# One pass over x with two K/V units beside it, four behind it, and three smaller moves in a hybrid attention block

**Profiler page.** One profiled execution on the slowest core, in us unless ns is written; L12 is line 12 of the kernel. 1 busy time (PEld: TensorE's weight loads), 2 busy tenths in 40 slices (PEclk: granted clock), 3 DMA queues, 4 the chain that ended last, 5 costly groups with the idle time before them and its releaser, 6 DMA issues.

```text
span 298.9 us, 4091 instructions; the slowest of 8 cores (289.9 to 298.9 us)
## 1 busy us (share of the span) xinstructions
PE 272.2 (91%) x1465; PEld 228.1 (76%) x1465; DVE 218.4 (73%) x303; ACT 180.6 (60%) x288; POOL 99.7 (33%) x73
## 2 busy tenths in 40 slices
PE   3998499999999999999389989979999999999990
PEld 3888289999988956557278878758888888888980
DVE  2899989412383086784567874999999999988934
ACT  5888323133005455865176686879887878886833
POOL 0869999319500955566809300000000000000000
PEclk9999969999999979999959999999999999999997
DMA  6984114795599694846592992688999999999402
GB/s 157 314 278 117 36 35 104 210 274 135 160 263 309 152 289 180 205 129 176 170 272 78 280 296 105 193 243 261 281 335 329 331 322 340 315 324 339 184 1 70
DMA packets 23644, 64.23 MB, mean 215 GB/s; under 512 B 3525, under 2 KB 6341, under 8 KB 23624
## 3 DMA queue, kind: packets, MB, share of 16 engines
q1 hardware_dynamic: 23184, 63.44, 70.1%
q10 hardware_dynamic: 440, 0.54, 0.6%
HBM read 60.81 MB, written 0.52 MB: 205 GB/s over the span
## 4 chain that ended last, share of the span: by engine, by line
PE 76%; DVE 11%; DMA 4%; issue 3%; ACT 2%; SPq 1%; ACTq 1%; DVEq 0%
PE psum L961 18%; PE psum L963 17%; PE psum L962 17%; PE psum L1088 5%; DVE xBlo L1386 4%; PE psum L1142 4%; PE psum L1198 3%; PE psum L1063 3%; DMA raw<-w_s 2%; PE psum L1213 2%; PE psum L1214 2%; DMA halo_low<-halo_in 2%; PE psum L1222 2%; DVE rstd L1392 2%; SPq L499 1%
## 5 line engine op out<-in xcount | busy, mean ns | idle before, releaser
L699 ACT ACTIVATE rhi<-raw 128x1024 fp32r<-128x1024 f32 (+1 forms) x83 | 84.9, 1050 | 32.8 <-PE psum L963 30.5
L1366 DVE TENSOR_TENSOR rlo<-raw,rhi 128x1024 fp32r<-128x1024 f32 x70 | 82.5, 1221 | 3.8 <-ACT rhi L699 2.1
L593 POOL TENSOR_TENSOR rlo<-raw,rhi 128x1024 fp32r<-128x1024 f32 (+1 forms) x21 | 49.6, 2375 | 44.3 <-ACT rhi L699 32.8
L961 PE MATMUL psum<-rhi,vhi 128*128 128x512 f32 (+1 forms) x96 | 36.4, 380 | 1.3 <-issue 1.3
L963 PE MATMUL psum<-rhi,vlo 128*128 128x512 f32 (+1 forms) x96 | 35.8, 372 | 0.0
L962 PE MATMUL psum<-rlo,vhi 128*128 128x512 f32 (+1 forms) x96 | 35.7, 372 | 0.0
L1626 DVE TENSOR_TENSOR ptlo<-psum,pthi 128x512 fp32r<-128x512 f32 (+1 forms) x28 | 18.8, 687 | 9.8 <-ACT pthi L857 9.4
L961 PE MATMUL psum<-xBhi,wshi 128*128 128x320 f32 x64 | 21.1, 329 | 5.3 <-DVE xBlo L1386 5.3
L857 ACT ACTIVATE pthi<-psum 128x512 fp32r<-128x512 f32 (+1 forms) x28 | 16.3, 606 | 14.4 <-PE psum L1198 8.0
L961 PEld LDWEIGHTS psum<-rhi,vhi 128*128 128x128 f32 x96 | 18.1, 188 | 5.0 <-ACT vhi L905 2.1
L1413 DVE TENSOR_TENSOR tmp<-psum,rstd 128x640 f32<-128x640 f32 (+1 forms) x10 | 6.9, 710 | 20.5 <-PE psum L963 20.5
(11 more groups left out here) (239 smaller groups left out, 634.5 us busy)
## 6 DMA issues: line engine op xcount, KB each, us to landing
raw<-w_gate SPq DMA_DIRECT2D x22, 512.0 KB, 12.4
raw<-w_up SPq DMA_DIRECT2D x22, 512.0 KB, 12.3
raw<-w_d SPq DMA_DIRECT2D x22, 512.0 KB, 18.1
raw<-w SPq DMA_DIRECT2D x8, 512.0 KB, 6.9
raw<-w_o SPq DMA_DIRECT2D x8, 512.0 KB, 6.0
raw<-x_b SPq DMA_DIRECT2D x8, 320.0 KB, 4.7
raw<-w_s SPq DMA_DIRECT2D x8, 256.0 KB, 6.0
raw<-w_q SPq DMA_DIRECT2D x4, 512.0 KB, 6.6
```

What stands on the lines that cost most here:

```text
L593: pool.tensor_tensor(dst, raw_of(p, n), as_f32(hi), ALU.subtract).then_inc(lo_pool, 1)
L699: act.activation(dst, raw_of(p, n), ACT.Copy).then_inc(w_hi, 1)
L961: pe.matmul(out, s_hi, m_hi_, start=start, stop=False)
L1366: dve.tensor_tensor(dst, raw_of(p, n), as_f32(hi), ALU.subtract).then_inc(lo_dve, 1)
```

**Timings so far.**

| what | value |
|---|---|
| time before, median of 3 | 301.92 us (300.49 to 301.95) |
| profiled execution: its own time | 300.76 us |
| its span, slowest core (core 4) | 298.9 us |
| spans of the eight cores | 289.9 to 298.9 us |
| mean granted TensorE clock, median of die 0 and of die 1 | 0.981, 0.964 |
| PE busy | 272.2 us (91%) |
| DVE busy | 218.4 us (73%) |
| ACT busy | 180.6 us (60%) |
| POOL busy | 99.7 us (33%) |
| DMA | 64.23 MB, mean 215 GB/s |

**Reference program.**

```python
def reference(x, ...):
    u = _rmsnorm(x, norm1_g)
    cb, cc, ch, q, kc, vc, ksl, vsl, kw, vw, g = split(u @ w_in)   # 512 x4, 128 x6, 24 columns
    conv_out = cb * causal_conv3(cc * ch, conv_w)
    # 8 heads of 64, 2 K/V heads: compressed, selected and window (512) branches, merged by sigmoid(g)
    #   compressed: blocks of 32 tokens of kc/vc, stride 16, + position, gelu(blk @ w1) @ w2
    nsa_out = _nsa(q, kc, vc, ksl, vsl, kw, vw, sigmoid(g), ...)
    h = x + concat(_rmsnorm(conv_out), _rmsnorm(nsa_out)) @ w_out
    u2 = _rmsnorm(h, norm2_g)
    h = h + (silu(u2 @ w_gate) * (u2 @ w_up)) @ w_down
    return _rmsnorm(h, norm_f_g)
```

**Modification.**

- x is loaded and split in one pass over all 1,024 tokens. Two units (kc, vc) are projected beside it, in step with the tiles of x; ks, vs (1,024 tokens) and kw, vw (640 tokens) follow. There are six units in place of ten.
- All remainders of the K/V weights of this pass ("ws") and all sums of squares are made on VectorE. GpSimd does neither.
- The inverse root is taken per token in a column form [128, 8]; a product of ones with a diagonal matrix spreads it over the partitions.
- kc and vc go to their stacks in 8 transfers in place of 16, and the stacks lie where the projection weights lie; q's high parts wait for both block tensors.
- The remainders of q's weights are made on VectorE, and the piece of the gates' weights is loaded behind the compression's weights.
- The second shift of u is issued behind the third high part of the probabilities, and its wait for u_ok goes with it.

The core of the diff; renames, places in memory and the new start of the first tile are left out:

```diff
 RAWS = []
 for _k in range(KD):
-    RAWS += [("xA", _k), ("ws", _k)]
-RAWS += [("xB", _k) for _k in range(KD)]
+    RAWS += [("ws", _k), ("x", _k)]
 EARLY = len(RAWS)
-RAWS += [("ww", _k) for _k in range(KD)]
+RAWS += [("ww", _j) for _j in range(2)]
 _first_conv = pieces_of("cc")[0]
-RAWS += [("r", _r) for _r in range(_first_conv)]
+RAWS += [("r", _r) for _r in pieces_of("q")]
 RAWS += [("w1", _j) for _j in range(8)]
+RAWS += [("r", _r) for _r in pieces_of("g")]
 RAWS += [("r", _r) for _r in range(_first_conv, len(RP))]
 
 LATE = pieces_of("o10")[0]
 ...
-    return p == ("ws", 0) or p[0] == "r" and p[1] >= LATE
+    return p[0] == "ws" or p[0] == "r" and (p[1] >= LATE or RP[p[1]][0] == "q")
 ...
-KV = [("ks", "A"), ("vs", "A"), ("kc", "A"), ("vc", "A"),
-      ("ks", "B"), ("kc", "B"), ("vc", "B"), ("vs", "B"), ("kw", "B"), ("vw", "B")]
+KV = ["kc", "vc", "ks", "vs", "kw", "vw"]
 KV_AT = {u: i for i, u in enumerate(KV)}
-KV_COL = {"ks": 0, "vs": 1, "kc": 2, "vc": 3, "kw": 0, "vw": 1}
-KV_BANK = {("ks", "A"): 0, ("vs", "A"): 1, ("kc", "A"): 2, ("vc", "A"): 3,
-           ("ks", "B"): 4, ("kc", "B"): 0, ("vc", "B"): 2, ("vs", "B"): 4, ("kw", "B"): 0, ("vw", "B"): 2}
-K_UNITS = [("ks", "A"), ("ks", "B"), ("kw", "B")]
-V_UNITS = [("vs", "A"), ("vs", "B"), ("vw", "B")]
-TMPS = 4
+KV_COL = {"kc": 0, "vc": 1, "ks": 2, "vs": 3, "kw": 0, "vw": 1}
+KV_BANK = {"kc": 0, "vc": 2, "ks": 4, "vs": 6, "kw": 0, "vw": 2}
+K_UNITS = ["ks", "kw"]
+V_UNITS = ["vs", "vw"]
+TMP_OF = {"kc": 0, "vc": 1, "ks": 2, "vs": 3, "kw": 2, "vw": 3}
 ...
+SHIFT_AT = 2
 ...
-        sq = at("sq", kib(R_DIST), [P, 2, NB_TOK])
+        sq = [at("sq0", kib(R_DIST), [P, SEQ]), at("sq1", kib(R_VS, 4), [P, SEQ])]
+        sums = at("sums", kib(R_VS), [P, SEQ])
+        diag = at("diag", kib(R_VS, 4), [P, SEQ // P, P])
 ...
+        def tokens(unit):
+            return (NA, NB_TOK) if unit in ("kw", "vw") else (0, SEQ)
 ...
+                if n == 0:
+
+                    sp.wait_ge(kv_mm, KV_AT["vc"] + 1)
                 for g in range(NKV):
-                    src = tmp[HD * g:HD * (g + 1), KV_AT[unit] % TMPS, :]
-                    if unit[1] == "A" and n == 0 and g == 0:
-
-                        sp.wait_ge(kv_mm, KV_AT[("vc", "A")] + 1)
-                    sp.dma_start(kcs[0:HD, n, g, t0:t0 + tn], src[:, 0:tn]).then_inc(arrived, 16)
-                    sp.dma_start(kcs[HD:P, n, g, t0 - 1 + skip:t0 - 1 + tn], src[:, skip:tn]).then_inc(arrived, 16)
+                    src = tmp[HD * g:HD * (g + 1), TMP_OF[unit], :]
+                    sp.dma_start(kcs[n][0:HD, g, :], src).then_inc(kc_out[n], 16)
+                    sp.dma_start(kcs[n][HD:P, g, 0:SEQ - 1], src[:, 1:SEQ]).then_inc(kc_out[n], 16)
 ...
-            for k in range(KD):
-                load(("ww", k))
-            stack_kc(("kc", "A"))
-            stack_kc(("vc", "A"))
-            for r in pieces_of("q"):
+            for j in range(2):
+                load(("ww", j))
+            for r in pieces_of("q")[:2]:
                 load(("r", r))
-            stack_kc(("kc", "B"))
-            stack_kc(("vc", "B"))
+            stack_kc(0)
+            stack_kc(1)
+            for r in pieces_of("q")[2:]:
+                load(("r", r))
+            for j in range(8):
+                load(("w1", j))
             load(("r", pieces_of("g")[0]))
-            for j in range(3):
-                load(("w1", j))
-            for j in range(3, 8):
-                load(("w1", j))
             for r in pieces_of("cc"):
                 load(("r", r))
 
 ...
-                        act.wait_ge(kv_mm, KV_AT[("vs", "B")] + 1)
+                        act.wait_ge(b_raw, 2)
+                        if k >= 2:
+                            act.wait_ge(kv_mm, KV_AT[("ks", "vs")[k - 2]] + 1)
 ...
+            def x_split(k):
+
+                p = ("x", k)
+                scale = g1[:, k:k + 1]
+                if k == 0:
+                    act.wait_ge(x0_in, 16)
+                    act.activation(xhi[:, k, 0:HALF], raw_of(p, HALF), ACT.Copy, scale=scale).then_inc(x_hi, 1)
+                    hi(("ws", k))
+                    act.wait_ge(raw_in[RAW_SLOT[p]], RAW_COUNT[p])
+                    act.activation(xhi[:, k, HALF:SEQ], raw_of(p, SEQ)[:, HALF:SEQ], ACT.Copy, scale=scale)\
+                        .then_inc(x_hi, 1)
+                    act.activation(sums[:, :], raw_of(p, SEQ), ACT.Square).then_inc(x_sq, 1)
+                    return
                 act.wait_ge(raw_in[RAW_SLOT[p]], RAW_COUNT[p])
-                dst = (xAhi if part == "A" else xBhi)[:, k, :]
-                act.activation(dst, raw_of(p, tn), ACT.Copy, scale=g1[:, k:k + 1]).then_inc(x_hi, 1)
-                if part == "A":
-                    hi(("ws", k))
-                if k == 0:
-                    act.activation(rstd[:, t0:t0 + tn], raw_of(p, tn), ACT.Square).then_inc(x_sq, 1)
-                else:
-                    m = (KD - 1) * (part == "B") + k - 1
-                    if m >= 2:
-                        act.wait_ge(x_acc, m - 1)
-                    act.activation(sq[:, m % 2, 0:tn], raw_of(p, tn), ACT.Square).then_inc(x_sq, 1)
+                act.activation(xhi[:, k, :], raw_of(p, SEQ), ACT.Copy, scale=scale).then_inc(x_hi, 1)
+                hi(("ws", k))
+                if k >= 3:
+                    act.wait_ge(x_acc, k - 2)
+                act.activation(sq[(k - 1) % 2][:, :], raw_of(p, SEQ), ACT.Square).then_inc(x_sq, 1)
 ...
-            act.wait_ge(u_ok, 2)
-            shift(act, u2, 2)
-            shift_halo(act, u2, 2)
-
             wait_lo(act, ("r", pieces_of("cb")[-1]))
             for kt in range(N_KT):
                 probs_hi(kt)
+                if kt == SHIFT_AT:
+                    act.wait_ge(u_ok, 2)
+                    shift(act, u2, 2)
+                    shift_halo(act, u2, 2)
 ...
+            def project_step(unit, k):
+
+                w = columns(unit)(k)
+                t0, tn = tokens(unit)
+                for n in range(2):
+                    t = slice(t0 + tn // 2 * n, t0 + tn // 2 * (n + 1))
+                    ins = mm3(psum[:, KV_BANK[unit] + n, 0:tn // 2], *w, xhi[:, k, t], xlo[:, k, t], k == 0,
+                              k == KD - 1)
+                if k == KD - 1:
+                    ins.then_inc(kv_mm, 1)
 ...
+            for k in range(1, KD):
+                pe.wait_ge(x_lo, k + 2)
+                wait_lo(pe, ("ws", k))
                 if k == KD - 1:
 
                     pe.wait_ge(consts, 1)
                     pe.wait_ge(x_acc, KD - 1)
-                    pe.matmul(psum[:, 7, 0:NA], ones[:, :], rstd[:, 0:NA], start=True, stop=True).then_inc(ss_mm, 1)
-                if k == 0:
-
-                    steps = [(lambda: wait_hi(pe, ("ws", 0)), wshi, xAhi), (lambda: pe.wait_ge(x_lo, 1), wshi, xAlo),
-                             (lambda: wait_lo(pe, ("ws", 0)), wslo, xAhi)]
-                    pe.wait_ge(x_hi, 1)
-                    for i, (ready, w, x) in enumerate(steps):
-                        ready()
-                        for unit in KV[:4]:
-                            c = slice(P * KV_COL[unit[0]], P * (KV_COL[unit[0]] + 1))
-                            pe.matmul(unit_psum(unit), w[:, 0, c], x[:, 0, :], start=i == 0, stop=False)
-                    continue
-                pe.wait_ge(x_lo, k + 1)
-                wait_lo(pe, ("ws", k))
-                for unit in KV[:4]:
-                    c = slice(P * KV_COL[unit[0]], P * (KV_COL[unit[0]] + 1))
-                    ins = mm3(unit_psum(unit), wshi[:, k, c], wslo[:, k, c], xAhi[:, k, :], xAlo[:, k, :], False,
-                              k == KD - 1)
-                    if k == KD - 1:
-                        ins.then_inc(kv_mm, 1)
-
-            def project(what):
-                unit = (what, "B")
-                hi_, lo_ = (wwhi, wwlo) if what in ("kw", "vw") else (wshi, wslo)
-                c = slice(P * KV_COL[what], P * (KV_COL[what] + 1))
-                b = KV_BANK[unit]
+                    for t in range(SEQ // P):
+                        pe.matmul(psum[:, 6, t:t + 1], sums[:, P * t:P * (t + 1)], ones[:, 0:1], start=True, stop=True)
+                    pe.matmul(psum[0:HALO, 7, 0:1], sums[:, OWN - HALO:OWN], ones[:, 0:1], start=True, stop=True)\
+                        .then_inc(ss_mm, 1)
+                for unit in first_units:
+                    project_step(unit, k)
 ...
             project("ks")
-
-            pe.wait_ge(x_acc, 2 * (KD - 1))
-            pe.wait_ge(root, 1)
-            for n in range(2):
-                pe.matmul(psum[:, 6 + n, 0:HB], ones[:, :], rstd[:, NA + HB * n:NA + HB * (n + 1)], start=True,
-                          stop=True)
-            pe.matmul(psum[:, 6, HB:HB + 1], rstd[:, OWN:SEQ], ones[:, 0:1], start=True, stop=True)
-            pe.matmul(psum[0:HALO, 7, HB:HB + 1], rstd[:, OWN - HALO:OWN], ones[:, 0:1], start=True, stop=True)\
-                .then_inc(ss_mm, 1)
-            pe.wait_ge(kv_scaled, 2)
```

(213 more changed lines are left out.)

163 lines of the change are left out of this document (54 added, 109 removed).

**Outcome.** The kernel now needs 2.1% more time.

The change made the kernel slower. In runs side by side on one chip it took 308.29 us (median) against 301.94 us, a ratio of 1.0214 with a 95% interval of 1.0181 to 1.0248: 6.35 us more. One execution in some sets, such as 316.38 us before and 319.72 us after, was in a slower state with a lower clock on one die; the medians include it, the ratios and intervals leave it out. The profiled execution has a span of 306.6 us on its slowest core in place of 298.9 us, at nearly the same granted clock of that core (0.962 and 0.966).

A forecast was written before the change was run, and what follows sets the result against it. The prediction took VectorE's remainders, holding TensorE up in the two passes over x, to set the pace where the change acts first. 2.5 + 2.1 = 4.6 us less, from 301.9 to 297.3 us, within 293.5 to 303.0.

The forecast's parts named there:

- an earlier q: Start of q on TensorE: some 3 us earlier, at 76 to 77 us; 2.5 us gained after 0.5 us off.
- the shift: Ahead of the probabilities: high part made beforehand, so VectorE starts on the remainder at once; 2.1 us less.
- at nothing: Late load of the gates' weight piece: taken to have no effect on the time.
- The pass: K/V over x: VectorE at 684 ns per 512 columns, 3.4 us per tile, done at about 34 us.
- The feared rival: In the pass: VectorE keeps 2.75 ns per column, ending at 64 us; some 315 us total; no separate chance given.
- The mis-sized term: After VectorE's end: TensorE has two units' last tile, the norm's spread, ks, vs, kw and vw, counted in columns.
- The new waits behind the pass: Before q: late kc and vc, q's remainders among VectorE's scalings, high parts waiting for blocks; 0.5 us taken off.
- the milder rival: Before q: stacks land late and hold q by 6 us, giving 303 us; no separate chance given.

**Why the prediction was wrong.**

I forecast 297.3 us, 4.6 us less, as 2.5 us from an earlier q and 2.1 us from the shift, with the move of the gates' weight piece "at nothing". The kernel took 308.29 us against 301.94 us.

**The main cause: the piece that was put at nothing.** The gates' weights are one small piece (24 columns for each of 8 channel tiles), but the pieces of weights take the buffers that they land in by place in a list. Put behind the compression's weights, it shifted the rotation of seven buffers by one for all pieces up to the end of cb, the last of the convolution's weights. The first piece of the output projection's weights then followed the last piece of cb in one buffer, and GpSimd ends that piece's remainder at 139.86 us. The queue issues in order, so the first six loads of these weights went out in a burst from 139.87 us, in place of one by one from 118.69 us. The next load held the queue for 11.90 us at its issue, and so the halo row of the first shift, a transfer of 2 KB, went out at 158.11 us in place of 147.45 us. It landed at 168.9 us, the convolution was late, and TensorE stood 6.4 us at its turn, where it had not waited before. With only the piece's buffer changed, so that all others got their old ones back, the whole change took 298.23 us, 0.990 of the kernel before; with only this piece moved in the kernel before, that took 309.15 us against 301.06 us. The step that failed is that a load order was judged by the size and the deadline of the piece moved, not by which buffer each later piece inherits. The diff showed the list, and the page of before showed no wait at that place, as there was none yet.

**The shift: right in mechanism, too small in size, and hidden in the kernel as changed.** I priced two issues and one high part at 2.1 us. With the weights on time it is worth about 3 us (301.32 us without it, 298.23 us with it; 3.4 us by the ratios 1.0013 and 0.990). The wait for the first remainder fell from 6.1 to 3.7 us, which is 2.4 us. TensorE's granted clock from 150 to 160 us was 0.89 with the late shift and 0.71 without it; the rest of the 3 us may lie there, but no run separates it. In the kernel as changed ScalarE met another wait at the same place, 4.53 + 1.39 us for the late output-projection weights, and putting the shift back made no clear difference (307.83 us; ratio 1.0241 against 1.0214, intervals overlapping).

**The pass: the rate was right, the sum was not.** I estimated that VectorE, rid of GpSimd's work beside it, would need 3.4 us for a tile and end near 34 us (the terms, 27 us for eight tiles and 8 us ahead of them, make 35). It needed 1.28 + 0.68 + 1.22 = 3.2 us and ended at 31.6 us. The feared rival, that VectorE keeps 2.75 ns per column, did not come: it fell to 1.25. The Trainium skill, SBUF — State Buffer, "Who interferes with whom", says that a VectorE instruction with two SBUF inputs contends with a GpSimd instruction that reads SBUF. The two rates agree with that; how long either held the other up no run shows. But q began 1.5 us earlier at best (77.8 us against 79.3); in three other runs of the same pass it began at 78.9, 78.9 and 79.3 us. With the shift put back and the buffers mended (the gates' piece in one of its own) the kernel took 301.32 us, ratio 1.0013 (0.9984 to 1.0041), so the pass brings nothing that can be measured. That run still loads the gates' piece late, which by itself costs 0.9 us between q and the convolution's first projection (cc): 44.2 us in place of 43.3 us, also where it is the only change; without it the pass may be worth some 0.6 us (an estimate: 0.9 less the 0.26 us by which 301.32 exceeds 301.06), and no run shows that.

The mis-sized term is TensorE's work behind VectorE's end. In the kernel before, VectorE was done at 37.2 us, 5.6 us later than in the new one, and TensorE then had 3.6 us of ks left and the product for the root (2.1 us): 5.7 us. The new one has the column sums (1.9 us), the twelve products of the last tile, most of them at 0.43 us each in place of 0.23 us, and the spread of the inverse root (1.73 us): 8.5 us, from 31.6 to 40.1 us, 2.8 us more. From there to q it took 37.9 us in place of 36.5 us: it had 3,328 columns of K and V left where the other had 3,200, and a wait of 1.04 us. So of VectorE's 5.6 us, 1.4 us were left at q. I had counted this work in columns and had no term for the column sums. The clock is not the difference between before and after: the stretch of the kernel before, 37.2 to 42.9 us, ran at 0.50, the lower level of 1.2 GHz, throughout, and that of the kernel after at 0.74 from 31.7 to 38.2 us. But the gain varies with it: the run with mended buffers and the early shift had 0.59 there, the column sums took 2.6 us, the stretch 9.9 us, and nothing was left at q.

**The new waits behind the pass.** I took off 0.5 us. kc and vc reach their stacks late, and between them and vs VectorE makes two of q's remainders, the distance penalties and a third remainder; TensorE waited 1.04 us for vs's scaling at 69.9 us. That term was small and of the right kind, and the milder rival, stacks that hold q by 6 us, did not come.

**The parts do not act alone.** The steps from the kernel before (301.06 us) to the pass with mended buffers and the early shift (301.32 us), to the same with the late shift (298.23 us) and to the whole change (308.29 us, from another set) add up by construction. What the runs add is that the last two depend on each other. With the shift early, the shifted rotation costs 307.83 - 301.32 = 6.5 us; with the shift late it costs 9.5 to 10 us, since it also takes away the 3 us that the late shift would bring.

**What to carry to other kernels.**

When pieces take buffers in rotation, moving one piece in the list changes the buffer of every later piece in the rotation: write out for each load the piece that it waits for, before and after, and look for the one whose predecessor is now freed last. On a queue served in order one blocked load holds back everything behind it, also a 2 KB transfer that a late stage needs. Here a buffer of its own for the moved piece gave back some 10 us. And when a producer gets faster, recount what the consumer must still do after the producer's end, at the clock that it will have there.

**What the runs showed of the hardware.**

- A single issue on the queue SP took 11.90 us (at 144.87 us, kernel after), with six loads of 512 KB each, taps of 256 KB and a shift of 254 KB issued in the 5 us before it; the median of the eight issues of these weights was 0.47 us. The two other runs with these loads late had a longest issue of 10.36 and 9.90 us, and the three kernels with them on time 3.35, 3.95 and 3.94 us. So a burst of late loads also holds the queue itself. What sets the limit was not measured.
- The 2 KB halo transfer behind that burst took 10.81 us from its issue to the release of GpSimd. Little of this is an effect of the burst: in the kernel before it took 10.1 us (147.45 to 157.55 us), and in the two runs with the gates' piece in its own buffer 8.7 and 8.1 us, with loads of 512 KB ahead of it as well. The Trainium skill, DMA: Bandwidth & Descriptors, "Two DMAs through the same engine are not ordered", says that within one queue of one DMA engine descriptors start in order; the long landing of so small a transfer fits that, though no run took the loads ahead of it away alone.
- VectorE's cost per column of the x remainder fell from 2.75 to 1.25 ns once GpSimd no longer worked beside it in the pass. A part of this is the width: a remainder of 384 columns took 0.62 us in the kernel before while GpSimd was idle (at 4.45 us), 1.6 ns per column. From this row and the one of 1,024 columns, 640 columns alone would take about 0.9 us, an estimate, against the 1.76 us measured beside GpSimd.
- Eight of the nine small products of one column each, for which 128 columns of weights are loaded every time, held TensorE for 1.92 us (16 instructions) in the kernel after and for 2.63 us in the run with mended buffers and the early shift. The granted clock from 31.7 to 38.2 us, from these products on, was 0.74 and 0.59; full matmuls had come before them.
